# Last down-projection group in three column passes, with the final scaling split over three engines

## What was changed

The last group's columns are cut into four pieces, which run in three passes over d: columns 512 to 1023 together with the 64 samples, then columns 0 to 383, then 384 to 511. Squares and their sums go over 576, 384 and 128 columns, in three buffers of their own behind `AT`. ScalarE multiplies the row by g right after its square (`Identity` with a scale, in place); the product with `RSB` is then divided: GpSimd takes rows 0 to 12 of the first pass, rows 0 to 6 of the second and rows 8 to 15 of the third (as two operations of four rows); VectorE takes the rest, and applies g as well as `RSB` to rows 0 to 7 of the third. y is stored in four rows at a time, 12 stores in all. The first unit's wait on `AT` is for the second block of the last up unit.

```diff
+LAST_COLS = [(512, 512), (1024, 64), (0, 384), (384, 128)]
-        DN_LAST = [(d, tb) for tb in range(3) for d in range(16)]
-        SS_AFTER = {(1, 1): 0, (7, 2): 1, (15, 2): 2}
+        DN_LAST = [(d, p) for d in range(16) for p in (0, 1)] + [(d, p) for p in (2, 3) for d in range(16)]
+        SS_AFTER = {(2, 2): (0, 1), (6, 3): (2,), (15, 3): (3,)}
...
+        A_DVE, B_DVE, C_DVE = (13, 14, 15), range(7, 16), range(8)
...
-            for tb, (c0, n) in enumerate(TBK):
-                for d in range(0, 16, 2):
-                    eng.wait_ge(s_y, 16 * tb + d + 2)
-                    src = X1Q[d // 4].rearrange("p (d t) -> p d t", d=4)[:, d % 4:d % 4 + 2, c0:c0 + n]
-                    eng.dma_start(out=y_d[:, d:d + 2, c0:c0 + n], in_=src).then_inc(s_out, 16)
+            ready = [[(4, 0), (8, 0), (12, 0), (13, 3)], [(17, 3), (20, 4), (20, 8), (20, 12)],
+                     [(20, 16), (20, 20), (21, 20), (22, 20)]]
+            for (c0, n), counts in zip(((512, 576), (0, 384), (384, 128)), ready):
+                for q in range(4):
+                    eng.wait_ge(s_yp, counts[q][0])
+                    if counts[q][1]:
+                        eng.wait_ge(s_yv, counts[q][1])
+                    src = X1Q[q].rearrange("p (d t) -> p d t", d=4)[:, :, c0:c0 + n]
+                    eng.dma_start(out=y_d[:, 4 * q:4 * q + 4, c0:c0 + n], in_=src).then_inc(s_out, 16)
...
+            for c0, n, rows, rs, base in ((512, 576, [d for d in range(16) if d not in A_DVE], 7, 0),
+                                          (0, 384, [d for d in range(16) if d not in B_DVE], 8, 16)):
+                for d in rows:
+                    eng.wait_ge(s_rs, rs)
+                    eng.wait_ge(s_gx, base + d + 1)
+                    eng.tensor_tensor(out=X1[d][:, c0:c0 + n], in0=X1[d][:, c0:c0 + n], in1=RSB[:, c0:c0 + n], op=ALU.mult
+                                      ).then_inc(s_yp, 1)
+            for q in (2, 3):
+                eng.wait_ge(s_rs, 9)
+                eng.wait_ge(s_gx, 32 + 4 * q - 4)
+                rows = X1Q[q].rearrange("p (d t) -> p d t", d=4)[:, :, 384:512]
+                eng.tensor_tensor(out=rows, in0=rows, in1=bc(RSB[:, 384:512], [[0, 4], [1, 128]]), op=ALU.mult).then_inc(s_yp, 1)
...
-                        eng.wait_ge(s_at, 24 * g + 21 + tb + 1)
+                        eng.wait_ge(s_at, 24 * g + (22 + tb if g < 7 else 23 if tb == 0 else 24))
...
+        SQ_COLS = [TB, TBK, [None, (512, 576), (0, 384), (384, 128)]]
+        SQW = [view(o_hc + 8 * NTOK * 2 + s * 2304, F32, 576) for s in range(3)]
...
-            for d, tb in DN_LAST:
-                eng.wait_ge(s_read["dve"], RANK[("dn", 7, d, tb)])
-                square(2, d, tb)
-                if (d, tb) in SS_AFTER:
-                    rsqrt_row(2, SS_AFTER[(d, tb)])
+            for d, p in DN_LAST:
+                if p > 0:
+                    eng.wait_ge(s_read["dve"], RANK[("dn", 7, d, p)])
+                    square(2, d, p)
+
+                    if p < 3 or d not in C_DVE:
+                        c0, n = SQ_COLS[2][p]
+                        eng.wait_ge(s_sq, SQ_STEP[(2, d, p)])
+                        eng.activation(out=X1[d][:, c0:c0 + n], in_=X1[d][:, c0:c0 + n], func=AF.Identity, scale=GV[:, 2, d:d + 1]
+                                       ).then_inc(s_gx, 1)
+                if (d, p) == (2, 2):
+                    last_scales((0, 1), 512, 576)
+                if (d, p) == (6, 3):
+                    last_scales((2,), 0, 384)
+            last_scales((3,), 384, 128)
...
+            def scale_out(d, p):
+                c0, n = SQ_COLS[2][p]
+                eng.wait_ge(s_rs, RSI[(2, p)])
+                if p < 3:
+                    eng.wait_ge(s_gx, 16 * (p - 1) + d + 1)
+                    eng.tensor_tensor(out=X1[d][:, c0:c0 + n], in0=X1[d][:, c0:c0 + n], in1=RSB[:, c0:c0 + n], op=ALU.mult
+                                      ).then_inc(s_yv, 1)
+                else:
+                    eng.wait_ge(s_read["dve"], RANK[("dn", 7, d, p)])
+                    eng.scalar_tensor_tensor(out=X1[d][:, c0:c0 + n], in0=X1[d][:, c0:c0 + n], scalar=GV[:, 2, d:d + 1],
+                                             in1=RSB[:, c0:c0 + n], op0=ALU.mult, op1=ALU.mult).then_inc(s_yv, 1)
+
+            held = None
+            for d, p in DN_LAST:
+                eng.wait_ge(s_read["dve"], RANK[("dn", 6, d, 2)])
+                mix_add(("dn", 7, d, p), d, p, LAST_COLS)
+                if p > 0:
+                    if held is not None:
+                        take_square(2, *held)
+                    held = (d, p)
+                if p == 2 and d in (7, 10, 13):
+                    scale_out(13 + (d - 7) // 3, 1)
+            take_square(2, *held)
+            for p, rows in ((2, B_DVE), (3, C_DVE)):
+                for d in rows:
+                    scale_out(d, p)
```

More of the change, by code:

```diff
@@ L208, in build @@
             else:
-                for d, tb in DN_LAST:
-                    unit(("dn", g, d, tb), "dve")
-                    if (d, tb) in SS_AFTER:
-                        unit(("ss", 2, SS_AFTER[(d, tb)]), "act")
+                for d, p in DN_LAST:
+                    unit(("dn", g, d, p), "dve")
+                    for k in SS_AFTER.get((d, p), ()):
+                        unit(("ss", 2, k), "act")
         def done(name):
@@ L221, in build @@
             LAST += [done(("up", g, f, 2)) for f in range(8)]
-            LAST += [done(("dn", g, 2 * i + 1, 2)) for i in range(8)]
+            LAST += [done(("dn", g, 2 * i + 1, 2 if g < 7 else 3)) for i in range(8)]
         BLK_WO, BLK_UP = 24, 40
@@ L228, in build @@
                 RSI[(k, tb)] = 3 * k + tb + 1
+        RSI.update({(2, 0): 7, (2, 1): 7, (2, 2): 8, (2, 3): 9})
         s_unit = sem("unit_done")
@@ L249, in build @@
         s_h2, s_at = sem("h2_ready"), sem("at_done")
-        s_y, s_out, s_copy = sem("y_ready"), sem("y_out"), sem("hist_out")
+        s_gx, s_yv, s_yp = sem("g_times_x"), sem("y_ready_dve"), sem("y_ready_pool")
+        s_out, s_copy = sem("y_out"), sem("hist_out")
+        A_DVE, B_DVE, C_DVE = (13, 14, 15), range(7, 16), range(8)
         def sync_program():
@@ L404, in sum_squares @@
             def sum_squares(k, tb, src, steps):
-                c0, n = (TBK if k else TB)[tb]
+                c0, n = (TB, TBK, LAST_COLS)[k][tb]
                 b = begin(("ss", k, tb))
@@ L535, in down @@
                 def down(d, tb):
-                    c0, n = TBK[tb]
+                    c0, n = (TBK if g < 7 else LAST_COLS)[tb]
                     slot = weights(BLK_UP + 16 * g + 8 + d // 2)
                     if d == 0:
-                        eng.wait_ge(s_at, 24 * g + 21 + tb + 1)
+                        eng.wait_ge(s_at, 24 * g + (22 + tb if g < 7 else 23 if tb == 0 else 24))
                     b = begin(("dn", g, d, tb))
@@ L552, in tensor_program @@
                         down(d, tb)
-                        if (d, tb) in SS_AFTER:
-                            k = SS_AFTER[(d, tb)]
+                        for k in SS_AFTER.get((d, tb), ()):
                             sum_squares(2, k, ACC, ACC_STEP[(2, 15, k)])
+        SQ_COLS = [TB, TBK, [None, (512, 576), (0, 384), (384, 128)]]
+        SQW = [view(o_hc + 8 * NTOK * 2 + s * 2304, F32, 576) for s in range(3)]
         ACC_STEP, SQ_STEP = {}, {}
@@ L562, in build @@
             for d, tb in order:
[L563 to L567, removed]
+                if (k, tb) != (2, 0):
+                    ns += 1
+                    if d > 0:
+                        na += 1
+                for t in (0, 1) if (k, tb) == (2, 1) else (tb,):
+                    SQ_STEP[(k, d, t)] = ns
+                    ACC_STEP[(k, d, t)] = na
         def scalar_program():
@@ L577, in rsqrt_row @@
                 c0, n = (TBK if k else TB)[tb]
-                i = RSI[(k, tb)]
                 b = got(("ss", k, tb))
@@ L684, in square @@
             def square(k, d, tb):
-                c0, n = TBK[tb]
+                c0, n = SQ_COLS[k][tb]
                 i = SQ_STEP[(k, d, tb)]
@@ L689, in square @@
                 else:
-                    dst = RR[i % 3][:, 0:n]
+                    dst = (RR if k == 1 else SQW)[i % 3][:, 0:n]
                     if SQ_STEP[(k, d, tb)] > 36:
@@ L713, in scalar_program, with last_scales @@
             eng.wait_ge(s_at, 192)
-            for d, tb in DN_LAST:
-                eng.wait_ge(s_read["dve"], RANK[("dn", 7, d, tb)])
-                square(2, d, tb)
-                if (d, tb) in SS_AFTER:
-                    rsqrt_row(2, SS_AFTER[(d, tb)])
+            def last_scales(pieces, c0, n):
+                for k in pieces:
+                    k0, kn = LAST_COLS[k]
+                    b = got(("ss", 2, k))
+                    eng.activation(out=RSB[:, k0:k0 + kn], in_=bank(b, kn), func=AF.Ln, scale=1.0 / D, bias=EPSC
+                                   ).then_inc(s_read["act"], 1)
```

(12 more changed lines are left out.)

## The computation

```python
def rmsnorm(x, g):
    y = x * lax.rsqrt(jnp.mean(x * x, axis=-1, keepdims=True) + EPS)
    return y * g

def sq_relu_mlp(h, w_up, w_down):
    a = jax.nn.relu(jnp.einsum('btd,df->btf', h, w_up))
    return jnp.einsum('btf,fd->btd', a * a, w_down)

x = x + sq_relu_mlp(rmsnorm(x, norm_ffn_g), w_up, w_down)   # D_MODEL 2048, D_FF 8192
y = rmsnorm(x, final_norm_g)
```

## Where the time went without the edit

| what | value |
|---|---|
| time, median of 3 runs | 1387.55 us (1387.15 to 1389.41) |
| profiled execution: its time, its span | 1389.08 us, 1388.0 us |
| spans of the 8 cores | 1380.0 to 1388.0 us |
| busy in the span: PE, DVE, ACT, POOL | 94%, 40%, 23%, 9% |
| chain that ended last: PE, DVE | 86%, 2% |
| stores of y | 16 of 512 KB and 8 of 64 KB |

### Profiler output for the unedited kernel

The page is one execution under the profiler, slowest core; times in us unless marked ns, Lnnn a source line. Parts: engine busy times, 40 slices in busy tenths (PEclk is TensorE's granted clock), DMA queues, the critical chain, the costliest instruction groups (busy, mean ns, idle before and its releaser), DMA issues.

```text
span 1388.0 us, 23962 instructions; the slowest of 8 cores (1380.0 to 1388.0 us)
## 1 busy us (share of the span) xinstructions
PE 1307.4 (94%) x8791; PEld 640.5 (46%) x8946; DVE 548.9 (40%) x1017; ACT 317.4 (23%) x592; POOL 118.9 (9%) x211
## 2 busy tenths in 40 slices
PE   4969899999999999999999999999999999999992
PEld 1434344444444444444444444444444444444441
DVE  3673565634441242233134224323412422331488
ACT  4605564554432100200110110020011002002232
POOL 1221111100000000000000000000000000000000
PEclk9989999999999999999999999999999999999996
DMA  8978567677439444444444444444444444444115
GB/s 193 226 160 157 96 117 146 128 221 145 77 59 171 72 67 76 76 65 73 76 71 68 76 73 67 75 76 68 71 76 73 67 75 77 66 73 76 31 48 211
DMA packets 43392, 135.99 MB, mean 98 GB/s; under 512 B 8288, under 2 KB 10464, under 8 KB 42720
## 3 DMA queue, kind: packets, MB, share of 16 engines
q0 software_dynamic: 25488, 89.73, 40.0%
q1 hardware_dynamic: 17792, 44.73, 11.0%
HBM read 201.37 MB, written 12.11 MB: 154 GB/s over the span
## 4 chain that ended last, share of the span: by engine, by line
PE 86%; issue 3%; SPq 3%; DMA 3%; DVE 2%; ACT 1%; POOL 0%; DVEq 0%; ACTq 0%; POOLq 0%
PE psum L532 34%; PE psum L543 33%; PE psum L503 9%; PE psum L401 6%; SPq L282 3%; PE psum L458 2%; DMA arena<-arena 2%; PE psum L435 1%; DMA arena<-xs 1%; DVE arena L734 0%; DVE arena L938 0%; POOL arena L341 0%; PE psum L482 0%; DVE arena L818 0%; PE psum L408 0%
## 5 line engine op out<-in xcount | busy, mean ns | idle before, releaser
L543 PE MATMUL psum<-arena 128*128 128x512 bf16 (+1 forms) x3011 | 471.1, 316 | 5.2 <-DVE arena L900 1.4
L532 PE MATMUL psum<-arena 128*128 128x512 bf16 (+1 forms) x3015 | 470.4, 316 | 3.0
L543 PEld LDWEIGHTS psum<-arena 128*128 128x128 bf16 x3072 | 231.2, 98 | 245.1 <-issue 3.5
L900 DVE TENSOR_TENSOR arena<-psum,arena 128x512 f32<-128x512 f32 (+1 forms) x432 | 220.4, 533 | 313.2 <-PE psum L543 257.2
L532 PEld LDWEIGHTS psum<-arena 128*128 128x128 bf16 x3072 | 230.9, 98 | 242.3 <-issue 1.1
L711 ACT ACTIVATE arena<-arena 128x512 bf16<-128x512 f32 (+1 forms) x192 | 90.0, 499 | 792.1 <-DVE arena L926 792.1
L926 DVE SCALAR_TENSOR_TENSOR arena<-psum,arena 128x512 f32<-128x512 f32 (+1 forms) x192 | 97.2, 533 | 372.8 <-PE psum L532 367.5
L401 PE MATMUL psum<-arena 128*128 128x512 bf16 (+1 forms) x1043 | 166.6, 319 | 3.5 <-DVE arena L775 2.1
L401 PEld LDWEIGHTS psum<-arena 128*128 128x128 bf16 x1056 | 83.6, 98 | 85.8 <-issue 8.8
L503 PE MATMUL psum<-arena 128*128 128x512 bf16 (+1 forms) x754 | 120.3, 320 | 1.1 <-ACT arena L679 0.4
L503 PEld LDWEIGHTS psum<-arena 128*128 128x128 bf16 x768 | 58.3, 99 | 63.2 <-issue 4.4
(11 more groups left out here) (56 smaller groups left out, 385.5 us busy)
## 6 DMA issues: line engine op xcount, KB each, us to landing
arena<-w_up POOLq DMA_DIRECT2D x64, 512.0 KB, 5.2
arena<-w_down POOLq DMA_DIRECT2D x64, 512.0 KB, 5.2
arena<-arena SPq DMA_DIRECT2D x128, 100.0 KB, 3.5
arena<-w_in POOLq DMA_DIRECT2D x24, 512.0 KB, 9.5
arena<-xr SPq DMA_DIRECT2D x4, 2176.0 KB, 12.1
arena<-xs SPq DMA_DIRECT2D x16, 512.0 KB, 11.8
arena<-w_out POOLq DMA_DIRECT2D x16, 512.0 KB, 6.4
y<-arena SPq DMA_DIRECT2D x16, 512.0 KB, 3.1
```

Of the source, the lines that this page charges most:

```text
L532: ins = eng.matmul(bank(b, n), W16[slot][:, c, :], H2T[:, c, c0:c0 + n], start=(c == 0), stop=(c == 15))
L543: ins = eng.matmul(bank(b, n), lhs, AT[:, f, c0:c0 + n], start=(f == 0), stop=(f == 7))
L900: eng.tensor_tensor(out=X1[d][:, c0:c0 + n], in0=bank(b, n), in1=X1[d][:, c0:c0 + n], op=ALU.add).then_inc(s_read["dve"], 1)
```

## A guess before measuring

The prediction took TensorE to bound the last down group from about 1300.1 us. Terms on the end's path summed to 75.9 us, ending at 1376.0; 1 us added for slower GpSimd and bunched stores gave 1377.0 us, range 1372.5 to 1383.0.

## Timing with the edit

The edit hardly moved the run time (+0.38%).

The changed kernel took 1393.62 us (median of 5 runs, 1392.55 to 1394.05) beside 1387.55 us for the kernel before; the ratio is 1.0038, with a 95% interval of 1.0024 to 1.0052. It is slower by about 0.4%.

The account below looks back on a forecast made before the run.

Parts of the forecast that it names:

- GpSimd's rows fit beside pass two: Last group: GpSimd's 13 rows of 576 columns, 15 us from about 1340, fit beside pass two; 7 others beside pass three.
- pass three: Third pass, like the old 64-column pass without its five long scalings, wider operations, g on ScalarE: 11.5 us.
- The price of a GpSimd row: GpSimd's multiplication of a 576-column row: 1.14 us, priced from its 1.01 us for 512 columns.
- The strongest way to slower: GpSimd against busy VectorE takes 2.5 us for 512 columns; its sets need 37, 13, 5 us; end about 1398 us.
- The 5% for slower: Whole program: chance 0.05 that the changed kernel is slower by over 0.2%.
- The sum without contention: Last group from 1300.1 us: the terms on the end's path come to 75.9 us, ending at 1376.0.
- Passes one and two: Last group's first passes: pass one 31.2 us, pass two 20.8, with 1.3 for the f32 sum-of-squares matmuls.
- the scalings at the end: After pass three: 9 multiplications of 384 columns and 8 of 128 on VectorE, about 6.5 us.
- the start's wait: Last group's start: about 1 us because the first unit now needs the second block of the squared activations.
- the stores' end: End of the program: 3.6 us for the last store.
- the change leaves little behind the last matmul: End of last group: little work remains after the last matmul; before, 32 scalings by VectorE alone took 13.8 us.

## Afterwards

### Why the prediction was wrong

The main cause: each of VectorE's operations with two SBUF inputs takes turns with GpSimd's multiplications, which also read SBUF. Without those multiplications the changed kernel took 1380.06 us; with them 1393.62. That kernel is 7.5 us faster than the one before (1387.55), but it leaves work out: with the same work done by VectorE it took 1388.28 us. When idle multiplications were given to GpSimd in the kernel before, a sum of squares there went from 0.68 to 1.26 us, so the new order of passes is not needed for it.

- **That GpSimd's rows fit beside pass two, so that its help is all but free: this step failed.** I priced GpSimd at its own 1.14 us a row, called it slower beside a busy VectorE, and added 1 us for that and the stores; what GpSimd would do to VectorE's operations stood at nothing. In pass two a sum of squares of 384 columns went from 0.55 to 1.30 us and a scaling of 576 columns from 0.75 to 1.96, while additions with one input in PSUM stayed at 0.55. That made pass two 9.3 us longer, and pass three and the tail 4.6. GpSimd's own rows came every 1.69 us, where the first, with no such operation of VectorE under way, took 1.41.
- **The price of a GpSimd row was misread too, which did not decide.** The 1.01 us for 512 columns is the mean of 24 multiplications, 16 of 512 columns and 8 of 94 ("+1 forms" in that line); those of 512 alone took 1.09 us and more, and GpSimd's first row of 576 columns 1.41. Thirteen of these are 18 us, which from 1340 us on would still have ended before pass three did.
- **The trace of the kernel before already had the sign.** At 58 us of it a multiplication of GpSimd's gate stage ran beside two of VectorE's sums of 512 columns, both inputs in SBUF; the pair took 2.36 us, where the pair before it took 1.48:

```profile
56.26 1.48 DVE L734 TENSOR_TENSOR arena<-arena 128x512 f32<-128x512 f32 x2
...
58.06 2.36 DVE L734 TENSOR_TENSOR arena<-arena 128x512 f32<-128x512 f32 x2
...
58.34 1.53 POOL L341 TENSOR_TENSOR arena<-arena 128x512 f32<-128x512 f32 x1
```

- **The strongest way to slower that I named had the right pair of engines and the wrong path.** It let GpSimd slow down to 2.5 us for 512 columns, so that the program waits for its last row and ends at about 1398 us. GpSimd took 1.69 us for 576 columns and was done at 1383.7 us, ahead of VectorE's last scaling at 1387.2; the time was lost on VectorE. The 5% for slower covered GpSimd's own speed alone.
- **The terms by stage.** The table sets the changed kernel beside the one without GpSimd's multiplications, from each group's first matmul; each number is the difference of two starts or ends in the timelines.

| stretch | changed, us | without GpSimd's multiplications, us |
|---|---|---|
| first matmul to pass two's first addition | 32.9 | 32.9 |
| to pass two's last addition | 29.8 | 20.5 |
| to the first scaling after the passes | 15.2 | 12.7 |
| to the end of VectorE's scalings | 8.5 | 6.4 |
| to the end of the span | 5.3 | 5.9 |
| sum | 91.8 | 78.4 |

GpSimd's first set costs 9.3 us in pass two, its second set 2.5 in pass three (sums of 128 columns at 0.88 us instead of 0.28), its last two operations 2.1 in the tail (two of VectorE's scalings of 384 columns at 1.61 us instead of 0.55). Pass one, before GpSimd starts, is the same to 0.1 us.

- **The sum without contention was 4 us short.** It gave 1376.0 us; the kernel without GpSimd's multiplications ended at 1379.9 in its profile. Passes one and two, 53.3 us in the sum, took 53.4 from the first matmul to pass two's last addition, and the scalings at the end 6.4 where the sum had 6.5. Too small were the start's wait (1.37 us, not 1), pass three (12.7, not 11.5) and the stores' end (5.9 us after the last scaling in that kernel, not the 3.6 of before).
- **That the change leaves little behind the last matmul** was true of VectorE's last scalings (13.8 us before, 8.5 after, 6.4 without GpSimd's multiplications), but not worth much by itself: with all the scaling on VectorE the kernel took 1388.28 us, level with before (ratio 1.0003, 0.9990 to 1.0017). The gain hung on moving the scaling to a second engine without cost.

### What to carry to other kernels

Before moving elementwise work from VectorE to GpSimd, list VectorE's operations in that stretch by where their inputs lie. Those with both inputs in SBUF took turns with GpSimd's multiplications here, one for one, so that the engines' times largely added up: a sum of 0.55 us and a GpSimd row of 1.41 us, each measured without the other in its way, became a step of 1.70 us for both. VectorE operations with an input in PSUM kept their length, so the move can be close to free beside those or beside an idle VectorE; no run here tried a stretch of that kind. The sign in a profile is that rows of one shape have two lengths, with the long ones lying exactly under the other engine's busy time. An engine's idle share (here GpSimd's 91% before the change) says nothing of what its use costs the others.

### What the runs showed of the hardware

GpSimd's slow-down and VectorE's are the same event seen from two sides: 1.69 us for a GpSimd row and 1.70 us for VectorE's step in pass two, 1.00 and 1.00 in pass three, so neither engine was favoured. GpSimd's fills of 512 columns took 0.52 us each and stretched no VectorE row.

TensorE's granted clock was 1.00 from 1340 to 1350 us and 0.95 from 1350 to 1362, a stretch in which TensorE was busy for 7.2 of 12 us; from 1362 to 1370 us it was at its lower level, 0.50. The kernel with no GpSimd multiplications had 0.92 from 1356 to 1367. The lower clock cost next to nothing here: from pass two's last addition to the end of the Exp over pass two's columns both kernels took 6.8 us (1363.44 to 1370.24 and 1354.96 to 1361.71).
